# The end of routing in a two-block kernel: bank-wise signals, token numbers inside the first gate products, first turn ahead of the second gather

**Profiler page.** The page is one execution under the profiler, slowest core; times in us unless marked ns, Lnnn a source line. Parts: engine busy times, 40 slices in busy tenths (PEclk is TensorE's granted clock), DMA queues, the critical chain, the costliest instruction groups (busy, mean ns, idle before and its releaser), DMA issues.

```text
span 889.1 us, 11951 instructions
## 1 busy us (share of the span) xinstructions
PE 852.6 (96%) x4903; PEld 546.5 (61%) x4903; DVE 363.1 (41%) x842; ACT 179.5 (20%) x366; POOL 87.2 (10%) x85
## 2 busy tenths in 40 slices
PE   6999999999999999999999999999998999999883
PEld 3446857766667774588868888877454334444331
DVE  5735756533223337665184532642255122111004
ACT  4126712100000000321224123431021111011001
POOL 0035242301010110300000000000030000000000
PEclk9999999999999999999999999999999999999998
DMA  9998786643334447023434223222997999999993
GB/s 373 427 421 307 263 353 259 262 189 139 115 134 180 189 189 284 1 95 108 176 114 171 96 97 115 83 95 95 369 382 261 407 362 421 422 421 426 419 414 138
DMA packets 23932, 217.23 MB, mean 244 GB/s; under 512 B 3068, under 2 KB 3348, under 8 KB 9154
## 3 DMA queue, kind: packets, MB, share of 16 engines
q1 hardware_dynamic: 21474, 205.76, 58.0%
q0 software_dynamic: 2400, 10.66, 3.1%
HBM read 215.50 MB, written 2.10 MB: 245 GB/s over the span
## 4 chain that ended last, share of the span: by engine, by line
PE 86%; DVE 4%; DMA 4%; SPq 3%; ACT 2%; issue 1%; DVEq 0%; POOLq 0%; ACTq 0%
PE psum L2500 12%; PE psum L2522 11%; PE psum L524 8%; PE psum L476 6%; PE psum L2279 6%; PE psum L1478 6%; PE psum L807 3%; PE psum L2472 3%; PE psum L2253 3%; PE psum L1533 3%; PE psum L1502 3%; DMA ring<-in_gates 3%; SPq L2121 2%; PE psum L601 2%; PE psum L2264 1%; PE psum L1448 1%
## 5 line engine op out<-in xcount | busy, mean ns | idle before, releaser
L2500 PE MATMUL psum<-hT,ring 128*128 128x256 f32 x512 | 115.3, 379 | 0.0
L2500 PEld LDWEIGHTS psum<-hT,ring 128*128 128x128 f32 x512 | 97.1, 190 | 24.8 <-issue 13.1
L524 PE MATMUL psum<-hT,ring 128*128 128x272 f32 x320 | 74.2, 393 | 0.0
L1478 PE MATMUL psum<-scr,hT 128*32 128x512 f32 (+1 forms) x240 | 69.1, 618 | 0.1
L1478 PE MATMUL psum<-ring,hT 128*32 128x512 f32 (+1 forms) x176 | 65.4, 605 | 3.7 <-issue 3.7
L524 PEld LDWEIGHTS psum<-hT,ring 128*128 128x128 f32 x320 | 60.6, 190 | 12.9 <-issue 0.5
L2988 DVE TENSOR_TENSOR scr<-ring 128x512 f32<-128x512 f32 x16 | 11.1, 691 | 119.4 <-PE psum L2522 119.4
L2522 PE MATMUL psum<-scr 128*128 128x512 f32 x128 | 59.7, 592 | 0.0
L476 PE MATMUL psum<-hT,ring 128*128 128x256 f32 x256 | 58.6, 383 | 0.0
L2279 PE MATMUL psum<-ring,hT 128*128 128x512 f32 (+1 forms) x128 | 54.5, 589 | 1.9 <-ACT hT L2596 1.9
L476 PEld LDWEIGHTS psum<-hT,ring 128*128 128x128 f32 x256 | 47.5, 190 | 7.0 <-issue 0.6
(11 more groups left out here) (579 smaller groups left out, 1275.4 us busy)
## 6 DMA issues: line engine op xcount, KB each, us to landing
ring<-in_stream SPq DMA_DIRECT2D x54, 2048.0 KB, 9.0
ring<-in_downs SPq DMA_DIRECT2D x16, 1024.0 KB, 20.7
scr<-in_gates SPq DMA_DIRECT2D x7, 2048.0 KB, 29.5
ring<-in_gates SPq DMA_DIRECT2D x6, 2048.0 KB, 22.6
scr<-in_gates SPq DMA_DIRECT2D x9, 1024.0 KB, 13.1
scr<-in_stream SPq DMA_DIRECT2D x4, 2048.0 KB, 17.1
scr<-in_downs SPq DMA_DIRECT2D x6, 1024.0 KB, 13.5
rowB<-in_rows POOLq DMA_DIRECT2D x5, 1024.0 KB, 12.0
```

Source lines behind the costliest of these rows:

```text
L524: last = mm(psum[:, g % 4, 0:L2], w[:, k, m * P:(m + 1) * P], hT[:, k, :], start=(k == 0), stop=(k == KD - 1))
L1478: last = mm(psum[i * w:(i + 1) * w, 2, :], xg[p % 2][:, k, i * w:(i + 1) * w], block_of(GATE[e], k), start=(k == 0), stop=(k == KD - 1))
L2500: last = mm(psum[:, f if f < 4 else 0, 0:NT], w[:, k, m * P:(m + 1) * P], hT[:, k, META:L2], start=(k == order[0]), stop=(k == order[-1]))
```

**Timings so far.**

| quantity | value |
|---|---|
| device time, median of 3 runs | 890.99 us (889.64 to 892.48) |
| profiled execution | 891.2 us, span 889.1 us |
| TensorE busy | 852.6 us, 96% of the span |
| VectorE / ScalarE / GpSimd busy | 363.1 / 179.5 / 87.2 us |
| DMA moved | 217.23 MB, mean 244 GB/s |
| DMA share, 720 to 840 us | 1.00 to 1.01, by windows of 40 us |
| indirect gather (`scr<-hrows,gidx`), issue to landing | 4 issues, median 8.2 us |

**Task.**

```python
combine = jax.nn.one_hot(g_idx, N_GROUPS)[:, :, None] * combine_e[:, None, :]
y = jnp.zeros_like(t)
for gi in range(N_GROUPS):
    hid = (jax.nn.silu(jnp.einsum("td,edf->tef", t, expert_w_gate[gi]))
           * jnp.einsum("td,edf->tef", t, expert_w_up[gi]))
    hid = hid * combine[:, gi, :, None].astype(hid.dtype)
    y = y + jnp.einsum("tef,efd->td", hid, expert_w_down[gi])
```

**Modification.** The gather of the first group signals after each bank: bank 0 through `cT`, bank 1 through `xg`. ScalarE answers for bank 0 through `ex01` instead of `xgv`, so the gate products start on bank 0 and wait for VectorE's bank 1 (`xgv` 1) only at the fifth feature block. The token numbers of the next two groups become a function, called inside the first gate products before the third feature block. For the first group alone, the turn stands ahead of the second group's gather on TensorE, and VectorE's copies are ordered the same way. The other lines renumber waits, as the counts of `xgv` and `cT` move by one.

```diff
@@ -1420,13 +1420,15 @@
                 for t in range(T):
                     last = mm(psum[:, k // 4, (k % 4) * P:(k % 4 + 1) * P], X[:, t, k * P:(k + 1) * P], first[:, t, :],
                               start=(t == 0), stop=(t == T - 1))
-            last.then_inc(S.xg, 1)
-            pe.wait_ge(S.cmb, 4)
-            for g in (1, 2):
-                for t in range(T):
-                    last = mm(psum[:, 3, g:g + 1], at_next[:, 2 * t, (g - 1) * P:g * P], C("tid", t, t + 1),
-                              start=(t == 0), stop=(t == T - 1))
-            last.then_inc(S.lg_mm, 1)
+                if k % 4 == 3:
+                    last.then_inc(S.cT if k == 3 else S.xg, 1)
+            def next_tokens():
+                pe.wait_ge(S.cmb, 4)
+                for g in (1, 2):
+                    for t in range(T):
+                        last = mm(psum[:, 3, g:g + 1], at_next[:, 2 * t, (g - 1) * P:g * P], C("tid", t, t + 1),
+                                  start=(t == 0), stop=(t == T - 1))
+                last.then_inc(S.lg_mm, 1)
 
             def full_table():
                 pe.wait_ge(S.entries, ENTRY_STEPS)
@@ -1468,10 +1470,17 @@
                         landed_wait(pe, GATE[e])
                     if len(group) == 4 and e in group[1:2] and p > LATE and GATE[e] != LAST_GATES[0]:
                         keep_warm(2, 3)
-                pe.wait_ge(S.xgv, 2 * (p + 1))
+                if p:
+                    pe.wait_ge(S.xgv, 2 * p + 1)
+                else:
+                    pe.wait_ge(S.ex01, 4)
                 if p:
                     pe.wait_ge(S.eu, p)
                 for k in range(KD):
+                    if p == 0 and k == 2:
+                        next_tokens()
+                    if p == 0 and k == KD // 2:
+                        pe.wait_ge(S.xgv, 1)
                     if p == NP - 1 and k == KD // 2:
                         landed_wait(pe, LAST_GATES[1])
                     for i, e in enumerate(group):
@@ -1507,7 +1516,7 @@
                 p = NP - 1
                 pe.wait_ge(S.sel, p + 1)
                 if half == 0:
-                    pe.wait_ge(S.xgv, 2 * NP + 1)
+                    pe.wait_ge(S.xgv, 2 * NP)
                 else:
                     pe.wait_ge(S.yv, 2 * NP - 1)
                 for t in range(T):
@@ -1523,7 +1532,7 @@
                         landed_wait(pe, DOWN[e])
                 pe.wait_ge(S.cTv, p + 1)
                 if p < NP - 1:
-                    pe.wait_ge(S.xgv, 2 * (p + 2))
+                    pe.wait_ge(S.xgv, 2 * p + 3)
                 for half in halves:
                     if p == NP - 1:
                         landed_wait(pe, DOWN[group[2 * half]])
@@ -1539,9 +1548,12 @@
 
             for p in range(NP):
                 gate_up(p)
+                if p == 0:
+                    turn(p)
                 if p < NP - 1:
                     gather(p + 1)
-                turn(p)
+                if p:
+                    turn(p)
                 if 0 < p <= LATE:
                     scatter(p - 1)
                 if p == NP - 1:
@@ -1636,8 +1648,12 @@
 
         def act_gathered(act):
             def gathered(p):
-                act.wait_ge(S.xg, p + 1)
-                nc.scalar.copy(xg[p % 2][:, 0:4, :].rearrange("p k n -> p (k n)"), b_(0)).then_inc(S.xgv, 1)
+                if p:
+                    act.wait_ge(S.xg, p + 1)
+                else:
+                    act.wait_ge(S.cT, 1)
+                nc.scalar.copy(xg[p % 2][:, 0:4, :].rearrange("p k n -> p (k n)"), b_(0))\
+                    .then_inc(S.xgv if p else S.ex01, 1)
 
             gathered(0)
             for p in range(NP):
@@ -1896,14 +1912,16 @@
             for p in range(NP):
                 dve.wait_ge(S.eg, p + 1)
                 if p:
-                    dve.wait_ge(S.cT, p)
+                    dve.wait_ge(S.cT, p + 1)
                 v.tensor_tensor(hp, psum[:, 2, 256:512], pg, ALU.mult).then_inc(S.eu, 1)
-                if p < NP - 1:
+                if 0 < p < NP - 1:
                     gathered(p + 1)
-                dve.wait_ge(S.cT, p + 1)
+                dve.wait_ge(S.cT, p + 2)
                 if p >= 2:
                     dve.wait_ge(S.used, DOWN[GROUPS_E[p - 2][-1]] + 1)
                 v.tensor_copy(turned[p % 2], psum[:, 3, 0:256]).then_inc(S.cTv, 1)
+                if p == 0:
+                    gathered(p + 1)
                 if p == 0:
                     full_entries()
                     dve.wait_ge(S.lg_mm, 5)
```

**After the run.** About level: a run takes 0.50% more time than it did.

The changed kernel takes 895.94 us in the median (894.3 to 898.1), the kernel before, measured beside it, 891.59 us (889.64 to 892.67). The ratio is 1.0050, 95% interval 1.0034 to 1.0066: about 4.4 us slower. The profiled execution took 895.0 us with a span of 893.0 us, against 891.2 and 889.1 us before.

What follows compares the result with a forecast made beforehand. Weight transfers were taken to bound the kernel after the first expert pair. Delay 1.7 us less 0.1 to 0.3 slack, about +1.5, plus 0.3 for traffic: +1.8 on 891.0, 892.8 us, range 890.4 to 895.4.

Steps and rivals of the forecast that it cites:

- the gain at the gate: At gate 0: products start at 674.1 us instead of 674.9, but token numbers cost 0.95 us inside; end 0 to 0.1 us earlier.
- the gather would move by what stands before it: Second pair's indirect gather: starts later by two gate steps, 4 products at 0.43 us a side by side pair, 1.7 us.
- TensorE's delay would reach the end almost whole: A TensorE delay before the 712 to 716 us hole reaches the end almost whole; chain about +1.5 us.
- The sum of +1.8 us: Whole kernel: about +1.5 us of chain plus 0.3 us for gather traffic, on 891.0 us, giving 892.8 us.
- The slack of 0.1 to 0.3 us: On TensorE's chain: 0.1 to 0.3 us subtracted from the 1.7 us delay, leaving about +1.5 us.
- in idle time: First turn, now ahead of the second gather: runs while TensorE is idle, because down 0 still waits for second pair's copies.
- The guess that more traffic would lengthen the gather by 0.3 us: Indirect gather: meets more weight traffic, since two pieces are released 0.85 us sooner; 0.3 us added.
- strongest way to a slower kernel: Indirect gather, issued behind weight pieces, takes 8.2 us instead of 6.37; chain +3.3 us, time 894.3 us; no separate chance given.
- the one hole in the weight transfers: DMA at 712 to 716 us, share 0.67: ends when TensorE frees the next slot; DMA otherwise busy nearly all the time.

**Why the prediction was wrong.**

**The main cause.** Moving the token numbers of the next pairs behind two steps of the first gate products delays the indirect gather of the second pair, and TensorE, which waits for it, loses its clock: the granted clock falls from 1.00 to 0.50, and the work behind the wait takes 2.85 us longer. The changed kernel took 1.0050 times the kernel before (about 4.4 us more). With the token numbers put back in front and the rest of the change kept, the ratio is 1.0003 (0.9994 to 1.0012). With the token numbers moved alone it is 1.0072. With the change complete and two dummy products that keep TensorE busy in its wait, it is 1.0022 (1.0013 to 1.0031). So of 4.4 us about 1.9 us is the later gather and about 2.5 us the clock; the split is rough, as the intervals show.

**What was right.** The forecast was that the gain at the gate would be nil, since the token numbers are paid inside the products instead of ahead of them; that the gather would move by what stands before it; that down 0, the down products of the first pair, would wait for it; and that TensorE's delay would reach the end almost whole, because the weight transfers are busy all the time behind it. All four hold in kind; the first gate products, forecast to end 0 to 0.1 us earlier, ended 0.3 us later. The delay at the second pair's first gate product (counted from the end of the first gather, one trace each) and the loss in the medians go together in all four kernels: 4.91 us and 4.4 us for the change, 1.79 and 1.9 with TensorE kept busy, 0.02 and 0.6 (within the noise) with the token numbers put back, 6.98 and 6.5 with them moved alone. The sum of +1.8 us, 892.8 us, is what the kernel does when its clock is kept: 1.9 us more than the kernel before. That it comes so near is in part luck. In the trace with the dummy products, counted from the end of the first gather, the indirect gather was issued 2.06 us later where 1.7 was forecast, and took 0.09 us longer where 0.3 was added; the two errors partly cancel. The slack of 0.1 to 0.3 us was right: 0.28.

**The step that failed.** The prediction let the first turn run "in idle time" and then carried the transposes and down 0 forward at the durations of the kernel before. It counted the longer wait of TensorE as time alone. In the changed kernel's trace that wait, 1.04 us and 1.49 us of idleness with 0.44 us of work between, is followed by a granted clock of 0.67 and 0.50, and the next work is longer: 1.94 us instead of 1.11 for the transposes, 5.67 instead of 3.65 for down 0, 2.85 us in all. That term was missing. The Trainium skill describes this behaviour in "TensorE: Matmul & The Clock Gate", Part 1: the lower clock is the resting state and activity lifts it. The trace agrees that there is a lower level (granted 0.50, with single down products of 1.06 us instead of 0.59), and that the clock came back with the work behind the wait (0.98 at 692 to 696 us); the run with the dummy products shows that activity kept the higher one.

**A term that was too small.** The gather's issue was put 1.7 us later; it was 2.15 us, since the two steps took 1.87 us and the token numbers 1.00 us instead of 0.80 in their new place (the rest, under 0.1 us, had built up in this trace before the change acts). The guess that more traffic would lengthen the gather by 0.3 us was near (6.75 against 6.37 us). The forecast's strongest way to a slower kernel, a gather of 8.2 us, did not happen: the kernel was slower for another reason, and its 895.94 us lies just above the range's end of 895.4 us.

**Where the loss shows.** The forecast looked for the loss at the one hole in the weight transfers, at 712 to 716 us. That hole kept its size (share 0.69 at 716 to 720 us). A new one opened before it, at 688 to 696 us (shares 0.65 and 0.29 where the kernel before has 1.01 and 1.02; 4.2 us of transfers short of a share of 1), because down 0 frees its slot at 693.8 us instead of 688.7. A share near 1.00 does not tell how little room there was: with the dummy products, where TensorE came only 1.8 us late, the share at 692 to 696 us had already fallen to 0.64.

**What to carry to other kernels.**

Before work is put ahead of a small product, follow what hangs on that product: here 0.8 us of matrix work started a transfer of 6.4 us that was the longest link of the stage, and with the clock kept the delay was paid almost whole (issued 2.06 us later, 1.9 us at the end). A wait that grows on TensorE has a second price, the clock of the work behind it; look at PEclk in the stretch behind each new idle spell, and price the next products at either level. Where such a wait can't be removed, dummy products that fit inside it are worth their place: two of them brought the changed kernel from 1.0050 to 1.0022.

**What the runs showed of the hardware that was not expected.**

The fall of the clock did not go by the longest single wait. In the change it came just as TensorE resumed at 685.27 us after spells of 1.04 and 1.49 us: in windows of 0.25 us the granted clock is 1.00 up to 685.25, 0.71 in the next, and 0.50 from 685.50 to 692.00. With the token numbers moved alone TensorE stood still for 3.81 us at a stretch, and yet the transposes right behind ran at full rate (1.11 us); the clock was 1.00 up to 688.25 us and 0.50 from 688.50 to 695.00, so that most of the down products (689.37 to 695.89 us) ran at the lower level. The kernel before, with spells of 0.70 and 0.94 us in the same place, kept 1.00, and so did the change with the token numbers put back, where the spells were 1.04 and 0.88 us. What decides the moment was not tried.
